# Long and short matmuls of a two-part weight product, put in pairs of one length, in a hybrid decoder trunk

## The diff under test

Within one column block, `wide_unit` issued for each chunk the long product and then the short one. Now the four chunks take turns: long, short, short, long, long, short, short, long. The products, their operands, their banks and their number stay. The first product of the bank (chunk 0, long) still clears it, and the end of the group is marked at the last long one, which is now the last product of the block and of the unit.

```
-                for k in range(4):
-                    w, c = slice(m * P, (m + 1) * P), 4 * kq + k
-                    pe.matmul(banks[m], whi[:, s, k, w], act2[:, c].rearrange("p a t -> p (a t)"),
-                              start=c == 0, stop=False, skip_group_check=True)
-                    ins = pe.matmul(banks[m][:, 0:SEQ], wlo[:, s, k, w], act2[:, c, 0], start=False,
-                                    stop=last and k == 3, skip_group_check=True)
+                w = slice(m * P, (m + 1) * P)
+                for k, high in ((0, True), (0, False), (1, False), (1, True),
+                                (2, True), (2, False), (3, False), (3, True)):
+                    c = 4 * kq + k
+                    if high:
+                        ins = pe.matmul(banks[m], whi[:, s, k, w], act2[:, c].rearrange("p a t -> p (a t)"),
+                                        start=c == 0, stop=last and k == 3, skip_group_check=True)
+                    else:
+                        ins = pe.matmul(banks[m][:, 0:SEQ], wlo[:, s, k, w], act2[:, c, 0], start=False,
+                                        stop=False, skip_group_check=True)
```

## What the kernel has to compute

```
def conv_ffn(h, w_up, conv_w, conv_b, w_down):
    u = h @ w_up                                  # 2048 -> 2 * 5632
    u = lax.conv_general_dilated(u, conv_w[:, None, :], ...) + conv_b
    gate, up = jnp.split(u, 2, axis=-1)
    return (jax.nn.silu(gate) * up) @ w_down      # 5632 -> 2048

for i in range(DEPTH):                            # DEPTH = 2
    h = h + mixer(rmsnorm(h, norm_mix[i]))
    h = h + mem_cross_attention(rmsnorm(h, norm_cross[i]), ...)
    h = h + conv_ffn(rmsnorm(h, norm_ffn[i]), ffn_w_up[i], ffn_conv_w[i], ffn_conv_b[i], ffn_w_down[i])
return rmsnorm(h, norm_final)
```

## Where the time went without the edit

| | us |
|---|---|
| median of 3 runs | 2417.02 (2415.07 to 2417.19) |
| the profiled execution | 2415.99 |
| its span, first to last instruction | 2414.2 |
| TensorE busy in it | 2371.1 (98%) |
| VectorE busy | 1752.7 (73%) |
| ScalarE busy | 1183.7 (49%) |

### Profiler output for the unedited kernel

How to read it: one execution, slowest core, us unless ns; L and a number is a source line. 1 busy time by engine, 2 the same in 40 slices (tenths; PEclk the granted TensorE clock), 3 DMA queues, 4 the chain that set the end, 5 groups by cost and what they waited for, 6 DMA issues and landing times.

```text
span 2414.2 us, 36272 instructions
## 1 busy us (share of the span) xinstructions
PE 2371.1 (98%) x14781; PEld 2108.1 (87%) x14781; DVE 1752.7 (73%) x2043; ACT 1183.7 (49%) x1363; POOL 8.6 (0%) x19
## 2 busy tenths in 40 slices
PE   6999999999999999999999999999999999999998
PEld 6898889988888888888899989899888888888887
DVE  5766667778787777777966866787676766666667
ACT  5544446654444444444535444456544444444444
POOL 1000000000000000000000000000000000000000
PEclk9999999999999999999999999999999999999999
DMA  7653433465555555555464554435555555555552
GB/s 261 210 175 107 138 115 116 164 204 187 192 190 191 191 187 185 184 194 189 157 211 155 175 168 147 173 132 181 182 187 192 191 191 185 183 188 191 191 186 93
DMA packets 211928, 424.90 MB, mean 176 GB/s; under 512 B 6896, under 2 KB 7168, under 8 KB 211200
## 3 DMA queue, kind: packets, MB, share of 16 engines
q1 hardware_dynamic: 211152, 421.69, 52.0%
q0 software_dynamic: 688, 1.96, 0.3%
HBM read 421.52 MB, written 2.10 MB: 175 GB/s over the span
## 4 chain that ended last, share of the span: by engine, by line
PE 95%; DVE 3%; ACT 1%; DMA 1%; issue 0%; SPq 0%; ACTq 0%; DVEq 0%
PE pair L343 33%; PE pair L345 17%; PE pair L317 14%; PE pair L319 13%; PE pair L318 13%; DVE wlo L234 1%; PE pair L629 1%; PE pair L620 0%; PE pair L640 0%; PE pair L619 0%; DMA raw<-in_x_w_kv 0%; ACT whi L226 0%; DMA raw<-in_mem 0%; PE pair L641 0%; PE pair L642 0%
## 5 line engine op out<-in xcount | busy, mean ns | idle before, releaser
L234 DVE TENSOR_TENSOR wlo<-raw,whi 128x2048 fp32r<-128x2048 f32 x396 | 905.1, 2288 | 332.2 <-ACT whi L226 331.2
L226 ACT ACTIVATE whi<-raw 128x2048 fp32r<-128x2048 f32 x396 | 757.0, 1914 | 692.9 <-PE pair L345 403.0
L343 PE MATMUL pair<-xx,whi 128*128 128x512 f32 x2880 | 1008.2, 396 | 0.0
L345 PE MATMUL pair<-xx,wlo 128*128 128x256 f32 x2880 | 802.5, 279 | 0.0
L343 PEld LDWEIGHTS pair<-xx,whi 128*128 128x128 f32 x2880 | 540.5, 188 | 129.6 <-issue 0.3
L345 PEld LDWEIGHTS pair<-xx,wlo 128*128 128x128 f32 x2880 | 542.0, 188 | 0.4
L317 PE MATMUL pair<-xx,whi 128*128 128x256 f32 x1184 | 343.3, 290 | 9.7 <-DVE wlo L234 9.2
L319 PE MATMUL pair<-xx,wlo 128*128 128x256 f32 x1184 | 336.5, 284 | 0.0
L318 PE MATMUL pair<-xx,whi 128*128 128x256 f32 x1184 | 336.5, 284 | 0.0
L317 PEld LDWEIGHTS pair<-xx,whi 128*128 128x128 f32 x1184 | 228.7, 193 | 19.8 <-issue 18.5
L318 PEld LDWEIGHTS pair<-xx,whi 128*128 128x128 f32 x1184 | 228.8, 193 | 1.5 <-issue 1.2
(11 more groups left out here) (204 smaller groups left out, 2683.6 us busy)
## 6 DMA issues: line engine op xcount, KB each, us to landing
raw<-in_ffn_w_up SPq DMA_DIRECT2D x176, 1024.0 KB, 5.0
raw<-in_ffn_w_down SPq DMA_DIRECT2D x88, 1024.0 KB, 5.0
raw<-in_diff_w_qkv SPq DMA_DIRECT2D x48, 1024.0 KB, 5.1
raw<-in_swa_w_qkv SPq DMA_DIRECT2D x20, 1024.0 KB, 5.1
raw<-in_x_w_kv SPq DMA_DIRECT2D x16, 1024.0 KB, 7.1
raw<-in_swa_w_o SPq DMA_DIRECT2D x16, 1024.0 KB, 5.0
raw<-in_diff_w_o SPq DMA_DIRECT2D x16, 1024.0 KB, 5.0
raw<-in_x_w_q SPq DMA_DIRECT2D x8, 1024.0 KB, 5.5
```

Source lines behind the costliest of these rows:

```text
L226: act.activation(whi[:, s], raw[:, s], ACT.Copy).then_inc(hi_ready, 1)
L234: dve.tensor_tensor(wlo[:, s], raw[:, s], whi[:, s].bitcast(F32), ALU.subtract)\
L343: pe.matmul(banks[m], whi[:, s, k, w], act2[:, c].rearrange("p a t -> p (a t)"), start=c == 0, stop=False, skip_group_check=True)
L345: ins = pe.matmul(banks[m][:, 0:SEQ], wlo[:, s, k, w], act2[:, c, 0], start=False, stop=last and k == 3, skip_group_check=True)
```

## Timing with the edit

New time over old: 0.9986, so close to no change.

The changed kernel takes 2412.80 us (median, 2411.55 to 2414.04) against 2416.64 us of the kernel before in the same runs. The ratio is 0.9986, with a 95% interval of 0.9980 to 0.9991. So it is 3.8 us or 0.16% faster: clear of no change by the interval, yet inside the 0.2% that the prediction had called its bound, and half of the 7.7 us forecast.

What follows compares the result with a forecast made beforehand. TensorE's wide-unit products were taken to bound the kernel. Only the slow rhythm's -8.1 us counted, all else 0: 2415.99 - 8.1 = 2407.9 us, or 2408.9 (say 2409) against the median; range 2403 to 2433.

Steps and rivals of the forecast that it cites:

- What bounds the kernel: TensorE, 98% busy, bounds the span; a nanosecond per long-short product pair in the wide units is 3.5 us of the end.
- Counts and joints: Wide units: same products, 0 us; 3520 of 7040 joints between neighbouring products change from unlike to equal lengths.
- the waits and the unit's end: Wide units: waits stay before the same first long products, the last product becomes long; 0 us.
- The slow rhythm in the order before: Alternation straight behind a uniform stream: 1232 pairs at 6.6 ns extra, 8.1 us, taken as gone.
- base price: Wide units: eight products cost 4 x 346.7 ns in either order, so the change is worth 0 where the rhythm is quick.
- unknown: Repeated joints of two equal products behind another length: bounds +17.6 us (long) and -6.0 us (short), taken as 0.
- The run-ins: First dozen or so products of uniform streams behind alternation: long ones +2 and +5 ns each, short ones -1.7 ns each.
- a pair above 347 ns in the first layer: Sign that the forecast is wrong: the joints would cost something by themselves.
- The sum: Whole kernel: 2415.99 - 8.1 = 2407.9 us, against the median 2408.9; forecast's own range 2403 to 2412, chance 0.43.
- the prediction's own measure: Average wide-unit pair under 347.6 ns means faster, over 350.4 slower; about 0.2% (4.8 us) can be told from no change.
- slow everywhere: Rival: each change of run starts the slow rhythm in both layers' wide units; +15.1 us, 2432 us; slower had chance 0.32.
- The second rival: No difference: entry phase sets the wide units' rhythm, or half the joints carry half the price; -4 to +4 us, 2417; chance 0.25.

Runs made afterwards that it cites:

- pairs: The changed kernel itself: long, short, short, long in all wide units, against the alternating kernel before; 2412.80 us, ratio 0.9986.
- the fours: Against the kernel before, all wide units issue each column block's four long products first, then its four short ones; 2421.42 us, ratio 1.0024.
- the disturbances: Alternating order with TensorE's step loop written out; first gate units of steps 2 to 9 each get another split, additional product or reordering; 2421.68 us, single execution.
- the sixteens: Against the kernel before, all wide units issue their 16 long products first, then their 16 short ones; 2411.74 us, ratio 0.9982.

## Looking back

### Why the prediction was right or wrong

- What bounds the kernel: right. The excess of TensorE's starts went through to the end to within 1.8 us, in both directions and over a range of 17 us.
- Counts and joints: as stated; the waits and the unit's end cost nothing that shows.
- The slow rhythm in the order before, worth 8.1 us: the term was right (8.2 by the finer starts), and so was "I take it as gone". In pairs the 353.3 ns are nowhere to be found. That it starts only behind a uniform stream was too narrow: a single unit in pairs starts it as well, and 16 pairs behind a wait were slow in the trace before already.
- **The step that failed is the base price**: "Where the rhythm is quick, the change is worth 0." The pairs have a pace of their own, 348.3 ns, 1.67 above the sum of the uniform streams, everywhere. 3520 x 1.67 = 5.9 us, put down as 0 and bounded at -14 to +9 for the whole. The mechanism stood in the text as unknown, and its size was missed. The expected steps of 227 and 120 ns did not come: a long product has 6.4 ns more, a short one 4.8 less. The run-ins had shown both signs (+2 and +5, -1.7 ns), and the prediction gave them no price because long runs settle at 120 and 226.7. Runs of two are too short to settle. The prediction named the sign of this beforehand: a pair above 347 ns in the first layer.
- The sum: -8.1 + 5.9 = -2.2 us, against -2.3 by the excess and -3.8 by the medians. 2412.8 lies inside the range, which was wide enough for every rival, and just outside the forecast's own range, which ended at 2412. By the prediction's own measure, 348.3 ns per pair is not under 347.6 and so counts as no difference. Only the way was forecast rightly: half of the gain was taken back by a term put at 0, and it need not have been the smaller one.
- The rivals: slow everywhere did not come; the decisive 350.4 ns per pair was not reached by pairs, but the fours reached it (350.8) and were slower by 5 us. The second rival, no difference between -4 and +4 us, is in size what came, though its picture (the steps stay slow, or half of the joints carry half of the price) is not. Its remark that something else than order decides was borne out by the disturbances.
- The formula of the Trainium skill (TensorE: Matmul & The Clock Gate, section Back-to-back issue gap), N/2.4 + 2.5 ns, stands there for an isolated product. Taken for every product of a stream, as the second rival took it, it would give all these orders the same time. The runs differ by 17 us with the same products, so here the measurement decides.

### What to carry to other kernels

In a stream of matmuls that is never idle, read the pace from the starts, per group of products and per stage, and compare it with the uniform streams of the same trace. Where one code runs at two paces, the order of a few products at the entry may be the cure, and nothing more; it can be tried by itself. But such a state is handed on past everything that follows without a break, and a wait can set it anew, so each stretch has to be read again after any change ahead of it.

### What the hardware showed that I had not expected

- Alternating products of 512 and 256 columns ran in either of two steady cycles with the clock granted in full: 346.7 ns per pair, or 353.3 (a cycle of three pairs in 1060 ns). Once in one, they stayed until other products or a wait came: 1984 pairs without a change in the first layer before.
- The cost of a change of length isn't additive: 0 in the quick alternation, 1.7 ns in pairs, 8 in fours, 10 behind runs of 16 or 32.
- The price of a change is a run-in: in the sixteens the first five long products lose 27 ns in all and the first two short ones give 7 back.
- Eight products in another order decide on the 124 pairs behind them.
- Open: what in TensorE holds this state. The runs show that the sequence of lengths and the state at the entry set it; they don't show the part of the engine that does. That banks and chunks have no part in it is shown for runs of two and of four, not for the alternation. Nor was a pause of a chosen length at the entry tried; the waits in the traces show only that one can change the pace.
